# A spatial gate and key norms moved into the input product, a join of two branches in three single passes, and GpSimd's first weight splits without their gates

## What was changed

It has three parts.

**Input stage.** The barrier and the spatial stage go. DVE does the value norm at the start of its input stage (`spatial_dve`); PE does a group of the spatial product behind each of the blocks 4 to 7, one of the first four decay tiles behind the blocks 8 to 11 (`lora_tile`; ACT evicts them, DVE scans them there), and the sums of one squared key tile behind the blocks 14 to 17 (`kk_sums`; ACT squares). The sums go into 48 columns, two for each 128 tokens of a tile; one bound, one root and one reciprocal at the end of the stage serve all four tiles. In the LoRA stage PE spreads the 12 columns of a tile over the partitions (`spread_kk`, into a buffer that all four tiles share), and DVE makes `kkT` with one instruction for each tile. The LoRA stage has 16 tiles left.

**Join.** `join_*` becomes two split products. ACT and DVE split the weight blocks two ahead, `zaT` and `ccT` during the last branch blocks, and `ymixT` slice by slice as it is made (`mix_low`). The first block of each product waits for its slices one by one. PE no longer waits for `tile_read` and for `join_ready` before it begins, and it writes other banks.

**GpSimd.** `split_go`, the wait for `h` and the argument `early` go; POOL takes its blocks in order as soon as the barrier opens and they have landed.

```diff
@@ split_pool
-        if early:
-            pool.wait_ge(split_go)
-            for j in range(SLOTS):
-                if j == early:
-                    pool.wait_ge(h_ready, KD)
-                one(j)
-            n -= SLOTS
@@ mixer_ab_in_pe
+        def spatial(g):
+            pe.wait_ge(group_read if g else values_ready)
+            for n in range(6):
+                dst = psum[6][:, P * n:P * n + P] if n < 2 else psum[4][:, P * (n - 2):P * (n - 2) + P]
+                ins = M.matmul(dst, vtok[:, n, P * g:P * g + P], wsT[:, P * g:P * g + P], start=True, stop=True)
+            ins.then_inc(prod.sem, 1)
...
+        def kk_sums(j):
+            pe.wait_ge(kk_squared)
+            for c in range(6):
+                ins = M.matmul(KK_SUMS[:, 12 * j + 2 * c:12 * j + 2 * c + 2], bprod[j % 2][:, P * c:P * c + P],
+                               halves[:, 0:P:64], start=True, stop=True)
+            ins.then_inc(kk_summed.sem, 1)
...
+            if SPATIAL_AT <= j < SPATIAL_AT + 4:
+                spatial(j - SPATIAL_AT)
+            if LORA_AT <= j < LORA_AT + 4:
+                lora_tile(j - LORA_AT)
+            if KK_AT <= j < KK_AT + 4:
+                kk_sums(j - KK_AT)
@@ mixer_ab_in_dve
+        spatial_dve(dve)
         for i in range(12):
             dve.wait_ge(tile_read)
...
+        dve.wait_ge(kk_summed, 4)
+        V.tensor_scalar(kk_cols, KK_SUMS, 1e-12, None, ALU.max).then_inc(ms_ready.sem, 1)
+        dve.wait_ge(root_ready)
+        V.reciprocal(kk_cols, kk_cols).then_inc(cols_ready.sem, 1)
@@ spatial_dve
-        for j in range(4):
-            link(dve, dve_step, V.tensor_scalar(kkT[:, j, :], kT[:, j, :], cols("b_kk", j), None, ALU.mult))
-            V.tensor_tensor(raw[j % 2][:, 0:T], kkT[:, j, :], kkT[:, j, :], ALU.mult).then_inc(made.sem, 1)
-            dve.wait_ge(sum_ready)
...
-            link(dve, dve_step, V.reciprocal(rtA, rtA))
-            link(dve, dve_step, V.tensor_tensor(kkT[:, j, :], kkT[:, j, :], rtA, ALU.mult))
@@ lora_pe
+        def spread_kk(j):
+            if j == 0:
+                pe.wait_ge(cols_ready)
+            else:
+                pe.wait_ge(kk_read)
+            for c in range(6):
+                for h in range(2):
+                    at = 12 * j + 2 * c + h
+                    ins = M.matmul(KK_RT[HALF[h], P * c:P * c + P], kk_cols[:, at:at + 1].to_broadcast([P, 64]), ident,
+                                   start=True, stop=True)
+            ins.then_inc(rt_spread.sem, 1)
+
         for pair in range(6):
+            if 1 <= pair <= 4:
+                spread_kk(pair - 1)
@@ lora_dve
+        for j in range(4):
+            dve.wait_ge(rt_spread)
+            V.scalar_tensor_tensor(kkT[:, j, :], kT[:, j, :], cols("b_kk", j), KK_RT, ALU.mult, ALU.mult)\
+                .then_inc(kk_read.sem, 1)
@@ join_pe
-        pe.wait_ge(tile_read, 2)
-        tile_read.skip(pe, -2)
-        pe.wait_ge(join_ready)
...
-            pe.wait_ge(landed[slot], 16)
-            for b, src in enumerate((zaT, ccT)):
+            pe.wait_ge(split_ready)
+            landed[slot].skip(pe, 16)
+            for b, (xh, xl, parts) in enumerate(((za_high, za_low, za_parts), (cc_high, cc_low, cc_parts))):
...
+                    for m, (w, x) in enumerate(three(wh_b[slot], ring_low[slot], xh, xl)):
...
-        pe.wait_ge(made)
@@ join_act
         for n in range(KD):
+            split_high_act(act, later + n, wh_b)
+            act.wait_ge(y_ready)
+            S.activation(hh_b[:, n, :], ymixT[:, n, :], ACT.Identity).then_inc(y_split.sem, 1)
@@ join_dve
         for n in range(KD):
+            split_low_dve(dve, later + n, wh_b)
             tile_ready(dve)
...
+            V.tensor_tensor(ymixT[:, n, :], ymixT[:, n, :], t2b[n % 2], ALU.add).then_inc(y_ready.sem, 1)
+            if n:
+                mix_low(n - 1)
+        mix_low(KD - 1)
```

More of the change, by code:

```diff
@@ L295, in weights_sp, with split_pool @@
         sp.items += n
-    def split_pool(pool, n, high, start, early=0):
+    def split_pool(pool, n, high, start):
         pool.items = start
@@ L702, in build, with lora_rows @@
     flat = lambda t: t.rearrange("p j t -> p (j t)")
-    vtok = flat(kd0T).rearrange("p (n c) -> p n c", n=6)
-    vsq = flat(GT[0]).rearrange("p (n c) -> p n c", n=6)
+    vtok = flat(GT0).rearrange("p (n c) -> p n c", n=6)
+    vsq, vz = flat(kT).rearrange("p (n c) -> p n c", n=6), kT[:, 0, :]
+    kk_cols = small[:, 96:144]
+    KK_SUMS, KK_RT = psum[7][:, 256:304], banks[:, 2304:3072]
+    values_made, values_ready = signal("gated_values_made"), signal("gated_values_ready")
+    lora_kept = signal("lora_tile_kept")
+    kk_squared, kk_summed, kk_read = signal("kk_squared"), signal("kk_summed"), signal("kk_read")
+    LORA_EARLY = [(0, 0, j) for j in range(4)]
+    SPATIAL_AT, LORA_AT, KK_AT = 4, 8, 14
+    def lora_rows(kind, d):
+        return slice(64 * d, 64 * d + 64) if kind < 2 else slice(0, P)
     wsT, bs_rep = flat(bT[1])[:, 0:512], flat(bT[1])[:, 512:1024]
@@ L746, in mixer_ab_in_pe, with lora_tile @@
         g0 = ADA_EARLY + 3
+        def spatial(g):
[4 more added lines that the diff above has]
+            ins.then_inc(prod.sem, 1)
+        def lora_tile(i):
+            kind, d, j = LORA_EARLY[i]
+            if i == 0:
+                pe.wait_ge(group_read)
+            else:
+                pe.wait_ge(lora_kept)
+            rows = lora_rows(kind, d)
+            for bank, seg in ((psum[6], BOTH[0]), (psum[4], BOTH[1])):
+                ins = M.matmul(bank[:, 0:seg[1]], loraw[rows, 512 * kind + P * j:512 * kind + P * j + P],
+                               lora[rows, kind, seg[0]:seg[0] + seg[1]], start=True, stop=True)
+            ins.then_inc(prod_act.sem, 1)
+        def kk_sums(j):
[4 more added lines that the diff above has]
+            ins.then_inc(kk_summed.sem, 1)
         def between(j):
@@ L769, in plain, with early_tile @@
             return evict
-        tiles_act(act, 3, plain(lambda i: uT[:, i, :], ACT.Gelu_apprx_tanh))
+        def early_tile(i):
+            kind, d, j = LORA_EARLY[i]
+            act.wait_ge(prod_act)
+            for bank, seg in ((psum[6], BOTH[0]), (psum[4], BOTH[1])):
+                a, b = seg[0], seg[0] + seg[1]
+                ins = S.activation(GT[d][:, j, a:b], bank[:, 0:seg[1]], ACT.Sigmoid, bias=cols("b_w0", 4 * d + j))
+            ins.then_inc(lora_kept.sem, 1)
+        tiles_act(act, 1, plain(lambda i: uT[:, 0, :], ACT.Gelu_apprx_tanh))
+        act.wait_ge(ms_ready)
+        S.activation(vstat[:, 0:24], vstat[:, 0:24], ACT.Sqrt).then_inc(root_ready.sem, 1)
+        tiles_act(act, 2, plain(lambda i: uT[:, 1 + i, :], ACT.Gelu_apprx_tanh))
         ada_keep(act, 1)
@@ L814, in mixer_ab_load_sp @@
         sp.e.dma_start(bs_rep, A["a_bs"].partition_broadcast(P)).then_inc(extra_in.sem, 16)
-    def spatial_pe(pe):
-        loaded(pe, 5)
-        pe.wait_ge(made)
[L820 to L827, removed]
-        for j in range(4):
[L829 to L840, removed]
     def spatial_dve(dve):
         loaded(dve, 5)
+        dve.wait_ge(values_made)
         link(dve, dve_step, V.tensor_tensor(vsq, vtok, vtok, ALU.mult))
@@ L899, in lora_pe @@
         for kind, d, j in LORA:
-            rows = slice(64 * d, 64 * d + 64) if kind < 2 else slice(0, P)
+            rows = lora_rows(kind, d)
             pe.wait_ge(tile_read)
@@ L2817, in branch_dve @@
                 V.tensor_tensor(ccT, ccT, spread, ALU.mult).then_inc(cc_scaled.sem, 1)
-            if i == CC + 10:
+            if i == CC + 7:
+                for h in range(4):
+                    dve.wait_ge(za_split)
+                    V.tensor_tensor(za_low[:, h, :], zaT[:, h, :], za_high[:, h, :].bitcast(F32), ALU.subtract)\
+                        .then_inc(za_parts.sem, 1)
+            if i == CC + 8:
                 dve.wait_ge(tile_read, 4)
@@ L2909, in _ @@
             weights_sp(sp, A["ab_in"], j + 1, start=j)
-        for _ in range(5):
+        for _ in range(4):
             phase(sp)
```

164 lines of the change are left out of this document (99 added, 65 removed).

## The program it belongs to

```
# first layer: spatial gate, and the keys of the recurrence
u, v = split(gelu(p[..., :1024]))
v = rmsnorm(v.reshape(.., chunks of 128 tokens, 4 groups, 128), g_v)
z = einsum('gpq,bnqgc->bnpgc', w_s, v) + b_s
gated = u * z
r, k, v = split(dwconv1d(p[..., 1024:2560], b_shift))
kk = heads(k * b_kk);  kk = kk * rsqrt(max(sum(kk * kk), 1e-12))
decay, a = from sigmoid(b_w0 + tanh(wd) @ b_w_up), sigmoid(b_a0 + ad @ b_a_up)
# second block, each of two layers: the join
y_a = o @ w_dn_out                     # delta rule branch, gated
y_b = (u * silu(z_b)) @ w_cf_out       # convolution branch
gate = sigmoid(gate_lg + gate_b)
y = gate[0] * y_a + gate[1] * y_b
x = x + y @ w_out
```

## Baseline

| what | value |
|---|---|
| median of three runs | 3624.88 us (3624.61 to 3629.6) |
| profiled execution, its own time | 3628.04 us |
| span of its trace, first to last instruction | 3626.3 us |
| PE busy | 3273.3 us, 90% of the span |
| DVE busy | 1791.7 us, 49% |
| ACT busy | 1029.8 us, 28% |
| POOL busy | 320.3 us, 9% |

### Its profile

How to read it: one execution, slowest core, us unless ns; L and a number is a source line. 1 busy time by engine, 2 the same in 40 slices (tenths; PEclk the granted TensorE clock), 3 DMA queues, 4 the chain that set the end, 5 groups by cost and what they waited for, 6 DMA issues and landing times. The chain is left out here.

```text
span 3626.3 us, 66868 instructions
## 1 busy us (share of the span) xinstructions
PE 3273.3 (90%) x29224; PEld 2492.2 (69%) x29224; DVE 1791.7 (49%) x2952; ACT 1029.8 (28%) x1996; POOL 320.3 (9%) x196
## 2 busy tenths in 40 slices
PE   4996589969899999989797899999988999988998
PEld 1775278855788875577696588646777755878764
DVE  2035755451576730062377388404766732766831
ACT  2010334421322210033332333203435312625320
POOL 1231000000344400033000000000000000000000
PEclk6998789989799999979798899998999999989999
DMA  6561000011122211102000133221210222210221
GB/s 253 203 249 53 0 3 5 5 60 47 35 64 60 61 58 58 59 32 72 1 1 2 51 97 94 87 86 60 76 37 9 78 79 61 85 44 4 68 78 64
DMA packets 62748, 230.11 MB, mean 63 GB/s; under 512 B 7457, under 2 KB 7969, under 8 KB 62241
## 3 DMA queue, kind: packets, MB, share of 16 engines
q1 hardware_dynamic: 62496, 226.36, 19.5%
HBM read 224.24 MB, written 2.10 MB: 62 GB/s over the span
## 5 line engine op out<-in xcount | busy, mean ns | idle before, releaser
L374 PE MATMUL bank<-arena,ring 128*128 128x512 f32 (+1 forms) x1440 | 520.8, 525 | 7.1 <-POOLq L277 7.1
L374 PEld LDWEIGHTS bank<-arena,ring 128*128 128x128 f32 x1440 | 275.8, 192 | 249.5 <-issue 236.8
L506 DVE TENSOR_TENSOR arena<-arena 128x768 f32<-128x768 f32 (+1 forms) x24 | 19.8, 826 | 428.4 <-ACT arena L1422 428.4
L1507 DVE SCALAR_TENSOR_TENSOR arena<-arena,vec 128x512 f32<-128x512 f32 (+1 forms) x220 | 199.0, 921 | 25.5 <-DVE arena L1505 0.2
L340 PE MATMUL bank<-h_high_ffn,w_high_ffn 128*128 128x256 f32 x704 | 183.7, 343 | 8.3 <-DVE h_low L542 7.9
L2087 DVE SCALAR_TENSOR_TENSOR x_all<-arena,vec,x_all 128x512 f32<-128x512 f32 x240 | 180.0, 750 | 10.4 <-ACT arena L2197 3.7
L340 PE MATMUL bank<-h_low,w_high_ffn 128*128 128x256 f32 x704 | 182.2, 340 | 0.0
L340 PE MATMUL bank<-h_high_ffn,ring_low 128*128 128x256 f32 x704 | 180.6, 337 | 0.0
L340 PE MATMUL bank<-h_high_d,w_high_d 128*128 128x512 f32 x384 | 157.3, 410 | 6.0 <-DVE h_low_d L2247 6.0
L1422 ACT ACTIVATE arena<-bank 128x512 f32<-128x512 f32 (+1 forms) x48 | 23.5, 524 | 487.2 <-PE bank L374 487.2
L1608 DVE SCALAR_TENSOR_TENSOR arena<-arena,vec 128x512 f32<-128x512 f32 x176 | 132.4, 752 | 45.5 <-ACT arena L1578 40.0
(11 more groups left out here) (487 smaller groups left out, 6835.2 us busy)
## 6 DMA issues: line engine op xcount, KB each, us to landing
arena<-in_ada_w_dram SPq DMA_DIRECT2D x96, 512.0 KB, 5.5
ring<-in_ffn_up_dram SPq DMA_DIRECT2D x88, 512.0 KB, 3.6
ring<-in_d_branch_dram SPq DMA_DIRECT2D x56, 512.0 KB, 3.6
ring<-in_ffn_down_dram SPq DMA_DIRECT2D x48, 512.0 KB, 3.6
ring<-in_d_in_dram SPq DMA_DIRECT2D x32, 512.0 KB, 3.6
ring<-in_ab_in_dram SPq DMA_DIRECT2D x19, 512.0 KB, 7.4
ring<-in_c_in_dram SPq DMA_DIRECT2D x17, 512.0 KB, 3.6
ring<-in_d_join_dram SPq DMA_DIRECT2D x16, 512.0 KB, 3.6
```

Of the source, the lines that this page charges most:

```text
L374: ins = M.matmul(bank_of(tile % 2, seg), ring[slot][:, k * P:(k + 1) * P], rhs(done + k, seg), start=(done + k == 0), stop=(done + k == su ...
L506: ins = V.tensor_tensor(total, total, sq(k)[:, lo:hi], ALU.add)
L1507: ins = V.scalar_tensor_tensor(y, a, w(dy, dx), y, ALU.mult, ALU.add)
```

## Forecast, written ahead of the run

PE bounds the input stage and join; the spatial stage is a chain between engines, and DVE is late in LoRA. Input and LoRA −47.8, joins −49.1, GpSimd +4: −92.9 from 3624.88 gives 3532 us, range 3519 to 3548.

## Measured

Run time went down by 2.9%.

The changed kernel takes 3522.47 us (median of four runs, 3519.53 to 3526.95) against 3627.24 us before, measured beside it (3624.61 to 3630.91): ratio 0.9712 with a 95% interval of 0.9695 to 0.9728. The forecast of 3532 was 9.5 us too high, and the time lies inside its range.

What follows compares the result with a forecast made beforehand.

Steps and rivals of the forecast that it cites:

- the spread did not run at half clock: Rival, LoRA stage: PE's spreads run at half clock throughout, +12.9 us, 3545; chance 0.12.
- PE never waited ahead of an inserted group: Rival, input stage: inserted work stalls PE, twelve waits of 2 us, +24 us, 3556; chance 0.02.
- the clock of the input stage stayed at 1.00: Rival, input stage: small matmuls bring its clock down, +142 us, 3674; chance 0.02.
- The mixer: Input and LoRA stage together: −74.5 + 17.7 + 2.2 + 6.8 = −47.8 us.
- 24 × 0.131 = 3.1 us: LoRA stage: PE's time for one spread of 24 instructions of 128 columns at full clock.
- +0.6: LoRA stage: its change if the two 64-partition halves of a spread run beside one another, instead of +6.8 us.
- The tail: End of the input stage: bound, root and inverse behind the last key tile, 0.3 + 1.63 + 0.30, +2.2 us.
- The inserted PE work: Input stage: four spatial groups 6.3, four decay tiles 5.7, four key-tile sums 5.7, together 17.7 us added to PE.
- All are under 5.56, though by 0.6 only: Join, per block: DVE 4.0 us, ACT 1.05 + 0.63, their loop about 4.9, against PE's block of 5.56.
- the rival built on it: Rival, join: bound by DVE and ACT with a loop of 6.2 us, +15 us, 3547; chance 0.07.
- −44 if both waits stay half: Join, two layers: gain of 44 us instead of 49.1 if PE's waits of 1.47 and 2.11 stay half.
- the second rival: FFN and mLSTM entries: GpSimd keeps DVE out while splitting four blocks, 17 us lost instead of 4, 3545; chance 0.07.

Runs made afterwards that it cites:

- run 5: Changed kernel with a spread's twelve matmuls reordered, six into the lower 64 partitions, then six into the upper, instead of alternating: 3531.58 us, 0.973 of the kernel before.
- run 11: Changed kernel with an added ACT copy of 128x1536 behind each of the eight first blocks of the join: 3529.29 us for the one execution.
- run 8: Changed kernel with the join's second product waiting for all eight input slices ahead of its first matmul: 3536.27 us, 0.9753 of the kernel before.
- run 2: Kernel before with the join's part of the change alone: 3576.02 us, ratio 0.9863.
- run 3: Kernel before with the GpSimd part of the change alone: 3629.83 against 3626.52 us, ratio 1.001.

## Review

### Why the prediction was right, step by step

**Right in kind throughout.** Three parts, two large gains and a small loss, in the sizes 54.8 (input, alone), 49.7 (join, alone) and some 3 us of loss (GpSimd): 101 to 102, beside the 104.5 that the ratio gives for all three (1 − 0.9712 of 3627.24); each of the first two is known to 5 or 6 us only. No rival came true: the spread did not run at half clock beyond the first, PE never waited ahead of an inserted group, the clock of the input stage stayed at 1.00.

**In size it was short.** The sum was −92.9; the medians moved by −104.8, the profiled pair by −109.2. The 16.3 us between the sum and the profiled pair are 12.9 in the mixer, 0.4 in the joins, 1.6 at the entries and 1.4 elsewhere. The time lies 3.5 us above the lower end of the range, so a little more of the same would have left it. Of the 12.9 some 3.7 are a clock that other executions of the same kernel show in part or not at all; that part of the profiled gain is chance, and no term of the forecast stands for it.

**The mixer was off by 12.9 us** (−60.7 instead of −47.8). By rows:
- *"24 × 0.131 = 3.1 us" for a spread.* The term that was mis-sized most. 0.131 is a twelfth of a row of 12, the end of its last instruction included (they start 0.112 apart), and it is of matmuls that use all 128 output partitions; neighbours that go to 64 each run side by side, 1.53 us in all, and 2.45 where run 5 keeps them apart. The text had this as its lower bound, "+0.6", and the stage came out at +0.7 ahead of its last four sums (the scans start 18.1 us into it instead of 10.7, less 6.7 for four scans). 6.1 us.
- *The four sums at the stage's end*, not in the forecast at all: 3 × 1.25 us in the profiled execution, 0 to 3.7 in others.
- *The tail*, 2.2 forecast and 0.8 measured, from PE's last block to the opening of the barrier (323.40 to 328.40 before, 339.6 to 345.4 after): ACT's table load of 1.28 found idle time. 1.4 us.
- *The inserted PE work*, 17.7 forecast, 16.1 by the stage. From start to start in the trace a spatial group takes 1.36 us (1.57 forecast), a decay tile 1.49 (1.42) and the sums of a key tile 1.26 to 1.36 (1.43), 16.6 in all. The rows of 12 and of eight that the forecast took for the first and the third hold the end of their last instruction, which PE's next work covers here. 1.6 us.

**The join was right in the sum, and its margin wrong.** 1.31 us per block, both waits hidden. "All are under 5.56, though by 0.6 only" is right as a loop (0.66 in the trace), but the rival built on it, 0.64 us lost in each of 16 blocks, does not hold: run 11 exceeded the period by as much in eight blocks, and PE waited 2.8 us, once. That blocks are split two ahead and the sums have two pairs of banks is the likely reason; no run took this lead away. That the slices hide the handing over, run 8 shows, 3.59 us where the working had 3.5. The bound "−44 if both waits stay half" is −45.6 by its own terms (2 × 1.79 less than 49.1); the second theory of run 2 took it over, and no conclusion hangs on it.

**GpSimd was right**, also in how: "I expect DVE to wait for the end of POOL's instruction" is what the additions do. It is +2.6 in the entries by the table of run 3, +4 forecast, split otherwise: 1.1 and 1.5 instead of 2.6 and 1.3. The Trainium skill (page "GPSIMD Engine Reference", section "Key points") names DVE instructions with two SBUF inputs among those that contend: here L530 is such an addition and is stretched from 0.95 to 2.25, while L527, with one input from PSUM, keeps 0.94 beside a running GpSimd. The strict reading, the second rival, fell: DVE gets in between GpSimd's instructions, and the longest addition read here took 2.87 us, 1.9 more than alone (run 3).

What stays open is why the last four sums of the LoRA stage run at 0.50 in one execution and at 1.00 in another; ahead of them PE idles 9.5 to 11.5 us in all of them.

### What to carry to other kernels

A chain of small steps between engines, run by itself behind a barrier, cost 74.5 us, and once it stood between the blocks of a product that PE bounds it took 16 us of PE's time there (with four decay tiles) and some 7 ahead of the next stage's first scan: look for producers that have a whole block's time before they are missed. A loop over two engines that is shorter than PE's block by a little was less dangerous here than its margin looked: eight blocks that were 0.62 us too long cost PE 2.82. And work that is off the path should not start where it holds up work that is on it: the early splits gained nothing and cost nearly 3 us.

### What was not expected of the hardware

Two matmuls with 64 output partitions each, alternating between the halves, take 0.064 us per instruction, against 0.102 where neighbours go to the same half (run 5): a pair starts 0.007 us apart and is as long as one. An addition of DVE with two SBUF inputs that meets a split of GpSimd ended 0.8 us behind that split in all 83 cases, and took 0.94 to 2.87 us by what was left of it. A wait of 3.59 us cost PE another 2.9 us, because it ran at clock 0.50 for 5.8 us behind it (run 8); after 2.82 us (run 11) nothing of the kind was seen. And the clock behind an idle time of 10 us differs between executions of one program, which moves this kernel by up to 3.7 us.
